# Attention units of equal key distance, early x loads with a running TensorE, norms spread by bf16 parts, and new planner lengths

## The edit

A unit now holds two key blocks for u > 0: key block u - 1 for the first query block of the pair and u + 1 for the second, which are at the same distance; unit 0 takes key blocks 0 and 1 for the second query block. The scores of a unit are four matmuls of 128 columns, one exponential covers the tile except in unit 0, and only the last unit of a head has the causal mask, in one matmul of 512 columns. GpSimd issues the x loads ahead of the load of the gate weights and of other fills, and TensorE runs 250 matmuls on a tile of ones before its first group. The diagonal tile is replaced by three bf16 parts of each norm, made by four small VectorE instructions, with twelve bf16 matmuls of 128 columns against the identity. The first two MLP weight slices are asked for after the last chunk's k and v groups, and its q and u groups, each slice behind its own. The lengths in the planner are new, and so the order on all engines.

```diff
+NWARM = 250
...
-UNITS = [(p, h, kb) for p in range(NC) for h in range(NH) for kb in range(4 * p + 3)]
+
+UNITS = [(p, h, u) for p in range(NC) for h in range(NH) for u in range(4 * p + 3)]
 UIDX = {u: n for n, u in enumerate(UNITS)}
 NU = len(UNITS)
 
 
-def is_last(n):
-    p, h, kb = UNITS[n]
-    return kb == 4 * p + 2
-
-
 def is_diag(n):
-    p, h, kb = UNITS[n]
-    return kb >= 4 * p + 1
+    p, h, u = UNITS[n]
+    return u == 4 * p + 2
+
+
+def key_blocks(n):
+
+    p, h, u = UNITS[n]
+    return (0, 1) if u == 0 else (u - 1, u + 1)
...
+def set_before(S):
+
+    if S >= 2:
+        return set_groups(S - 2)
+    return [g for g in groups_of(7) if g[0] in ("kv", "qu")[S]]
...
-        P.add("POOL", ("x", c), 1.2, 0.2, [fin(g) for g in groups_of(c - 2)] if c >= 2 else [])
+        P.add("POOL", ("x", c), 0.7, 0.2, [fin(g) for g in groups_of(c - 2)] if c >= 2 else [])
...
-    P.add("POOL", ("places", 0), 3.0, -0.5)
+        P.add("ACT", ("sg", c), 7.0, 1.6, [("W", c, cg) for cg in range(4)] + [("gev", c, i) for i in range(2)])
+        P.add("DVE", ("car", c), 0.3, 1, [("sc", c, cg) for cg in range(4)])
+        P.add("POOL", ("mx", c), 2.36, 1, [("sc", c, cg) for cg in range(4)] + [("sg", c)] + casts(WU))
+
+    P.add("POOL", ("places", 0), 3.0, 0.3, [("x", 1)])
...
-        P.add("PE", ("S", n), 0.36 if is_diag(n) else 0.25, 1, [("qp", i), ("kev", p if is_last(n) else kb // 4, h)] +
+        P.add("PE", ("S", n), 0.45 if is_diag(n) else 0.25, 1, [("qp", i)] +
+              [("kev", b // 4, h) for b in key_blocks(n)] +
               ([("ex", n - NS)] if n >= NS else []) + ([("S", n - 1)] if n else []))
-        us = 0.8 if is_last(n) or h == 0 else 0.613
+        us = 0.86 if u == 0 else 0.578
...
-            P.add("POOL", ("ws", S, part), 1.2, 0.2,
-                  [fin(g) for g in (set_groups(S - 2) if S >= 2 else groups_of(7))])
+            P.add("POOL", ("ws", S, part), 0.6, 0.2,
+                  [fin(g) for g in set_before(S)])
...
+            def spread(B, q):
+
+                for t in range(4):
+                    for x in range(3):
+                        ins = e.matmul(B[:, t * 128:(t + 1) * 128], lhsT=RP[:, q, x, t:t + 1].to_broadcast([128, 128]),
+                                       rhs=ident, start=(x == 0), stop=(x == 2))
+                return ins
...
-                    ins = e.matmul(B[:], lhsT=ones_f[:], rhs=D4[:].rearrange("p s t -> p (s t)"), start=True,
-                                   stop=True)
+                    ins = spread(B, g[1] % 2)
...
-                if is_last(n):
-                    w.wait_ge(s_kev, count["kev", p, h])
-                    for x in range(2):
-                        kT = K[:, p, h, (2 + x) * 128:(3 + x) * 128]
-                        for m in range(2):
-                            e.matmul(B[:, (2 * x + m) * 128:(2 * x + m + 1) * 128], lhsT=kT,
-                                     rhs=Qp[:, m * 256 + 128:(m + 1) * 256], start=(x == 0 and m == 0), stop=False)
-                    ins = e.matmul(B[:, 256:512], lhsT=ident, rhs=negm.unsqueeze(1).to_broadcast([128, 2, 128]),
-                                   start=False, stop=True)
-                else:
+                for x, kb in enumerate(key_blocks(n)):
                     w.wait_ge(s_kev, count["kev", kb // 4, h])
                     kT = K[:, kb // 4, h, kb % 4 * 128:(kb % 4 + 1) * 128]
                     for m in range(2):
-                        ins = e.matmul(B[:, m * 256:(m + 1) * 256], lhsT=kT, rhs=Qp[:, m * 256:(m + 1) * 256],
-                                       start=(m == 0), stop=(m == 1 and not is_diag(n)))
-                    if is_diag(n):
-                        ins = e.matmul(B[:].rearrange("p (m q) -> p m q", m=2)[:, :, 0:128], lhsT=ident,
-                                       rhs=negm.unsqueeze(1).to_broadcast([128, 2, 128]), start=False, stop=True)
+                        if u == 0:
+                            q0, c0 = m * 256 + 128, (2 * x + m) * 128
+                        else:
+                            q0 = c0 = m * 256 + x * 128
+                        ins = e.matmul(B[:, c0:c0 + 128], lhsT=kT, rhs=Qp[:, q0:q0 + 128],
+                                       start=(x == 0 and m == 0), stop=(x == 1 and m == 1 and not is_diag(n)))
+                if is_diag(n):
+                    ins = e.matmul(B[:], lhsT=ident, rhs=negm.unsqueeze(1).to_broadcast([128, 4, 128]), start=False,
+                                   stop=True)
...
-                for s in ([4 * p + 2, 4 * p + 3] if is_last(n) else [kb]):
-                    w.wait_ge(s_vea if v_on_act(s // 4) else s_ved, count["vev", s // 4, s % 4])
-                w.wait_ge(s_cpool, 4 if p >= 4 and kb >= 16 else 3)
-                if is_last(n):
-                    for m in range(2):
-                        for x in range(2):
-                            ins = e.matmul(O[:, m, 129:258], lhsT=Pt[:, (2 * x + m) * 128:(2 * x + m + 1) * 128],
-                                           rhs=V[:, 4 * p + 2 + x, h, :], start=False, stop=(x == 1))
-                else:
-                    for m in range(2):
-                        for b in range(2):
-                            ins = e.matmul(O[:, m, b * 129:(b + 1) * 129],
-                                           lhsT=Pt[:, m * 256 + b * 128:m * 256 + (b + 1) * 128], rhs=V[:, kb, h, :],
-                                           start=(kb == 0 and b == 0), stop=False)
+                for kb in key_blocks(n):
+                    w.wait_ge(s_vea if v_on_act(kb // 4) else s_ved, count["vev", kb // 4, kb % 4])
+                w.wait_ge(s_cpool, 4 if u >= 15 else 3)
+                for m in range(2):
+                    for x, kb in enumerate(key_blocks(n)):
+                        p0 = (2 * x + m) * 128 if u == 0 else m * 256 + x * 128
+                        o0 = 129 if u == 0 else x * 129
+                        ins = e.matmul(O[:, m, o0:o0 + 129], lhsT=Pt[:, p0:p0 + 128], rhs=V[:, kb, h, :],
+                                       start=(u == 0 and x == 0), stop=(x == 1 and is_diag(n)))
                 ins.then_inc(s_pv, 1)
 
+
+            w.wait_ge(s_cpool, 1)
+            for i in range(NWARM):
+                e.matmul(S[NS - 1][:, 0:128], lhsT=ones_bf[:], rhs=ones_bf[:], start=True, stop=True)
...
             def exps(n):
-                p, h, kb = UNITS[n]
+                p, h, u = UNITS[n]
                 B, Pt = S[n % NS], PT[n % NPT]
                 w.wait_ge(s_s, n + 1)
                 if n >= NPT:
                     w.wait_ge(s_pv, n - NPT + 1)
-                if is_last(n):
+                if u == 0:
                     for x in range(2):
-                        col = 30 + x if h == 0 else 32 * h + 30 + x
+                        col = 32 * h + 31 + x - (4 * p + 3)
                         ins = e.activation(out=Pt[:, x * 256:(x + 1) * 256], in_=B[:, x * 256:(x + 1) * 256],
                                            func=AF.Exp, bias=BT[:, col:col + 1], scale=0.125)
-                elif h == 0:
-                    Bm, Pm = (a[:].rearrange("p (m q) -> p m q", m=2) for a in (B, Pt))
-                    for b in range(2):
-                        col = 31 + kb - (4 * p + 1 + 2 * b)
-                        ins = e.activation(out=Pm[:, :, b * 128:(b + 1) * 128], in_=Bm[:, :, b * 128:(b + 1) * 128],
-                                           func=AF.Exp, bias=BT[:, col:col + 1], scale=0.125)
                 else:
-                    col = 32 * h + 28 + kb - 4 * p
+                    col = 32 * h + 31 + u - 1 - (4 * p + 1)
                     ins = e.activation(out=Pt[:], in_=B[:], func=AF.Exp, bias=BT[:, col:col + 1], scale=0.125)
...
-            e.tensor_copy(out=idf[:], in_=ident).then_inc(s_cdve, 1)
...
+            def parts(r, q):
+
+                step(e.tensor_copy(out=RP[:, q, 0, :], in_=r))
+                step(e.tensor_tensor(out=RD[:], in0=r, in1=RP[:, q, 0, :], op=ALU.subtract))
+                step(e.tensor_copy(out=RP[:, q, 1, :], in_=RD[:]))
+                return e.tensor_tensor(out=RP[:, q, 2, :], in0=RD[:], in1=RP[:, q, 1, :], op=ALU.subtract)
+
+            def norm_parts(c):
                 w.wait_ge(s_pw, count["pw", c])
-                w.wait_ge(s_cdve, 6)
                 if c:
-                    w.wait_ge(s_f, fpos["bc", c - 1])
-                e.tensor_tensor(out=D4[:], in0=idf[:].unsqueeze(1).to_broadcast([128, 4, 128]),
-                                in1=RS[:, c, :].unsqueeze(2).to_broadcast([128, 4, 128]), op=ALU.mult).then_inc(s_d4, 1)
+                    w.wait_ge(s_d4, count["d4", c - 1])
+                if c >= 2:
+                    w.wait_ge(s_f, fpos["bc", c - 2])
+                parts(RS[:, c, :], c % 2).then_inc(s_d4, 1)
...
-            e.dma_start(out=wgate_b[:], in_=wgate[:, :, :]).then_inc(d_gate, 16)
             e.memset(ones_bf[:], 1.0)
-            e.memset(ones_f[:], 1.0)
...
```

(82 more changed lines are left out.)

3 lines of the change are left out of this document (removed).

## What the kernel has to compute

```python
h = rmsnorm(x, norm_mix_g)                      # x: (4, 4096, 1024) float32
q, k, v, u, g = split(h @ w_in)                 # 512 columns each
s = einsum(q * d**-0.5, k) - slope[h] * (qpos - kpos)      # causal, two maps per head
p = softmax(s); p = p[map 0] - lam * p[map 1]
A = rmsnorm(p @ v, subln_g) * (1 - lambda_init)
R = rg_lru(conv4(u)) * gelu(g)
x = x + concat(A, R) @ w_out
x = x + relu(rmsnorm(x, norm_mlp_g) @ w_up)**2 @ w_down    # 1024 -> 4096 -> 1024
y = rmsnorm(x, final_g)
```

## Baseline

| quantity | before |
| --- | --- |
| time, median of 3 runs | 1170.91 us (1170.87 to 1172.4) |
| profiled execution, its own time | 1171.16 us |
| span of that execution, slowest of 8 cores | 1170.0 us (all cores 1165.0 to 1170.0) |
| PE busy | 1063.7 us, 91% |
| ACT busy | 639.4 us, 55% |
| DVE busy | 610.7 us, 52% |
| POOL busy | 233.8 us, 20% |
| mean granted TensorE clock, core 1 | 0.974 of full speed |

### Profiler output for the unedited kernel

How to read it: one execution, slowest core, us unless ns; L and a number is a source line. 1 busy time by engine, 2 the same in 40 slices (tenths; PEclk the granted TensorE clock), 3 DMA queues, 4 the chain that set the end, 5 groups by cost and what they waited for, 6 DMA issues and landing times.

```text
span 1170.0 us, 22554 instructions; the slowest of 8 cores (1165.0 to 1170.0 us)
## 1 busy us (share of the span) xinstructions
PE 1063.7 (91%) x7648; PEld 611.5 (52%) x7648; DVE 610.7 (52%) x1231; ACT 639.4 (55%) x1052; POOL 233.8 (20%) x254
## 2 busy tenths in 40 slices
PE   0788798889999999996999999999999899999994
PEld 0355455656667667675666644444444344444441
DVE  1268878796685767564222344343447243434435
ACT  1355967879798999989988721111222221211221
POOL 2122524434141242314111100000003200000000
PEclk9899899999999999998999999999999899999997
DMA  9702020202020200008500565444446635454403
GB/s 237 213 1 38 1 37 1 38 3 36 1 38 2 38 2 2 1 2 128 162 2 1 113 150 83 80 80 73 73 73 139 150 48 82 78 82 73 73 1 144
DMA packets 9615, 75.40 MB, mean 64 GB/s; under 512 B 1184, under 2 KB 1568, under 8 KB 1696
## 3 DMA queue, kind: packets, MB, share of 16 engines
q0 software_dynamic: 6480, 46.40, 25.3%
q1 hardware_dynamic: 3024, 27.56, 6.7%
HBM read 111.97 MB, written 8.39 MB: 103 GB/s over the span
## 4 chain that ended last, share of the span: by engine, by line
PE 79%; ACT 6%; issue 6%; DVE 5%; DMA 2%; POOL 1%; DVEq 0%; ACTq 0%; SPq 0%; POOLq 0%
PE F L600 52%; PE O L733 9%; PE S L708 8%; PE F L648 4%; DMA X<-xb 2%; ACT PT L827 1%; PE F L593 1%; PE F L654 1%; PE F L627 1%; DVE UC L997 1%; ACT W L804 1%; ACT PT L823 1%; DVE RI L1020 1%; ACT RI L793 1%; PE O L728 1%
## 5 line engine op out<-in xcount | busy, mean ns | idle before, releaser
L827 ACT ACTIVATE PT<-S,BT 128x512 bf16<-128x512 f32 x384 | 241.6, 701 | 32.0 <-PE S L708 28.9
L733 PE MATMUL O<-V,PT 128*128 128x129 bf16 x2048 | 200.4, 221 | 22.0 <-ACT PT L823 7.8
L708 PE MATMUL S<-QP,K 128*128 128x256 bf16 x1024 | 198.1, 277 | 1.0 <-DVE QP L1035 0.7
L733 PEld LDWEIGHTS O<-V,PT 128*128 128x128 bf16 x2048 | 147.9, 98 | 83.8 <-issue 58.7
L863 ACT ACTIVATE AM<-R 128x512 bf16<-128x512 f32 x64 | 40.2, 630 | 238.3 <-DVE R L1101 238.3
L600 PE MATMUL F<-X,WIN 128*128 128x512 bf16 x512 | 134.7, 396 | 33.3 <-DMA X<-xb 28.0
L1101 DVE SCALAR_TENSOR_TENSOR R<-F,RBM 128x512 f32<-128x512 f32 x128 | 88.5, 692 | 136.1 <-PE F L600 135.8
L600 PE MATMUL F<-AM,WS 128*128 128x512 bf16 x640 | 154.7, 380 | 0.6 <-DVE K L1109 0.3
L600 PE MATMUL F<-LM,WS 128*128 128x512 bf16 x640 | 155.1, 379 | 0.0
L600 PE MATMUL F<-HM,WS 128*128 128x512 bf16 x512 | 113.1, 379 | 0.0
L600 PE MATMUL F<-V,WS 128*128 128x512 bf16 x512 | 112.6, 382 | 0.0
(11 more groups left out here) (121 smaller groups left out, 1269.5 us busy)
## 6 DMA issues: line engine op xcount, KB each, us to landing
WS<-wml POOLq DMA_DIRECT2D x36, 1024.0 KB, 15.2
X<-xb POOLq DMA_DIRECT2D x8, 1024.0 KB, 10.5
K<-win SPq DMA_DIRECT2D x2, 2048.0 KB, 23.4
X<-xo SPq DMA_DIRECT2D x2, 2048.0 KB, 13.3
K<-xo SPq DMA_DIRECT2D x2, 2048.0 KB, 14.5
yT<-X SPq DMA_DIRECT2D x4, 1024.0 KB, 9.1
yT<-K SPq DMA_DIRECT2D x4, 1024.0 KB, 4.1
V<-win SPq DMA_DIRECT2D x1, 2048.0 KB, 24.0
```

The costliest lines, as they stand in the source:

```text
L708: ins = e.matmul(B[:, m * 256:(m + 1) * 256], lhsT=kT, rhs=Qp[:, m * 256:(m + 1) * 256], start=(m == 0), stop=(m == 1 and not is_diag(n)))
L733: ins = e.matmul(O[:, m, b * 129:(b + 1) * 129], lhsT=Pt[:, m * 256 + b * 128:m * 256 + (b + 1) * 128], rhs=V[:, kb, h, :], start=(kb == 0 ...
L827: ins = e.activation(out=Pt[:], in_=B[:], func=AF.Exp, bias=BT[:, col:col + 1], scale=0.125)
```

## Expected

The prediction took TensorE and ScalarE as both close to full in attention, ScalarE nearly but not wholly the limit. Gains of 12 + 6 + 3 + 3 = 24 us off 1170.9 gave 1147 us, range 1132 to 1161.

## Timing with the edit

Run time went up by 0.73%.

The kernel after takes 1181.03 us, median of 4 runs, against 1171.22 us for the kernel before on the same chip: a ratio of 1.0073, 95% interval 1.0059 to 1.0087. The change costs about 9 us where a gain of 24 us was forecast. "x us less than after" means the difference of two ratios times 1171 us.

What follows compares the result with a forecast made beforehand.

Steps and rivals of the forecast that it cites:

- 128 head-0 units with one exponential instead of two save ScalarE 21 us: Attention exponentials: a whole tile costs 0.63 us, a half 0.40 us, so ScalarE loses about 128 x 0.16 = 21 us.
- Of these, 12 us arrive at the end: Attention: ScalarE is nearly but not wholly the limit, so 12 us of its 21 us were counted as gain.
- nearly the limit: Attention, 300 to 350 us: PE busy 49.34 and ACT 46.50 of 50 us; ScalarE nearly but not wholly limits.
- Four score matmuls of 128 columns cost what two of 256 did: Attention scores: after such a foursome the next matmul starts 0.22 us later, the 2.4 GHz pace, so no loss.
- The way to slower that the forecast named: Attention: doubled weight loads of 512 units not hidden, 0.1 us each, 51 us, about 1198 us; slower had chance 0.07.
- x asked for 7 us sooner and PE kept running gain 6 us at the start: Kernel start: x issued some 7 us sooner and PE kept running before were counted as 6 us of a possible 10.
- The forecast's own warning: Kernel start: all weights still share the same DMA bandwidth, so only 6 us of a possible 10 were counted.
- PE kept running brings it up to speed: Kernel start: the first twelve matmuls, 0.44 us each at the 1.2 GHz level, improve; part of the 6 us.
- Norm spreads save 0.2 us each: Norms: sixteen spreads shrink from four passes of 512 columns to 1,536 columns, about 0.2 us each, 3 us in all.
- The first MLP slices, asked for earlier, and the new order fill 3 us of PE's 9.2 us hole at 500 to 550 us: 500 to 550 us, PE idle 9.2 us: earlier-requested MLP slices and the new order should fill about 3 us.

## Looking back

### Why the forecast of a gain was wrong

The forecast was 1147 us, 24 us less than before, with a range of 1132 to 1161; the kernel became 0.73% slower, about 9 us.

**The main cause** of the loss is the order of the instructions, not their work: the planner was told 0.578 us for an exponential over a whole tile. With 0.63 us (and 0.80 instead of 0.86 for a pair of halves) and nothing else changed, the kernel took 1167.4 us, a ratio of 0.9965 to the kernel before where the kernel after has 1.0073: 12.6 us less than after and 0.35% less than before. 0.578 us is near the pace of exponentials that follow one another undisturbed, and the mean share of one over the whole kernel is 320.5/512 = 0.626 us. These two fences show the undisturbed pace in the kernel after, from ACT's timeline: 24 in 14.15 us is 0.590 us each, 8 in 4.74 us is 0.593, with the last one's tail inside.

```profile
616.35 14.15 ACT L830 ACTIVATE PT<-S,BT 128x512 bf16<-128x512 f32 x24 [0.28 <-PE O L739]
```
```profile
560.03 4.74 ACT L830 ACTIVATE PT<-S,BT 128x512 bf16<-128x512 f32 x8 [0.68 <-PE S L718]
```

With the short length the planner let attention run further ahead of the projections. Twice between 300 and 400 us ScalarE then stood idle for 5.7 and 6.3 us before the first exponential of a new pair of query blocks, while PE did projections. The last chunk's RG-LRU result was mixed at 612 us instead of 558, the residual load and with it the evictions of the output projection waited for that, and only 13.7 us of MLP work instead of 31.6 lay under attention.

Where PE's time went can be counted: each matmul at its columns divided by 2.4 GHz (a float32 spread as four passes of 512 columns, 0.85 us, which fits the 1.02 us that one lasted near 663 us; the 250 matmuls on ones as nothing), and what is left of a stretch is lost. In us, from the PE timelines of the profiled executions:

| stretch | before | regrouped units alone | after | after, with lengths of 0.63 and 0.80 and x held back |
| --- | --- | --- | --- | --- |
| 0 to 100 us | 53.9 | 56.2 | 63.0 | 60.3 |
| 100 to 300 us | 46.8 | 42.9 | 43.2 | 33.6 |
| 300 to 500 us | 18.8 | 20.7 | 28.6 | 21.7 |
| 500 to 600 us | 23.5 | 24.1 | 12.4 | 21.1 |
| 600 to 700 us | 8.3 | 8.7 | 18.4 | 8.4 |
| whole, to the MLP's last matmul | 170.3 | 171.7 | 186.0 | 165.4 |

Against before, after lost 15.7 us more and had 3.4 us less work (977.3 against 980.7 us); that is the 12.2 us by which the MLP's last matmul ends later (1163.3 against 1151.1 us). It lost them at the start, between 300 and 500 us, and from 600 us on, where attention had PE to itself until the residual had landed. With the better lengths most of the last two is gone.

Step by step, as the forecast put it:

- *128 head-0 units with one exponential instead of two save ScalarE 21 us.* Right in size: ACT's busy time fell by 19.5 us, from 639.4 to 619.9.
- *Of these, 12 us arrive at the end.* This is the first step that failed. With the regrouped units alone on the kernel before, the time was 1172.1 us, a ratio of 1.0004 with an interval of 0.9993 to 1.0014: nothing arrives. That PE and ACT were both nearly full between 300 and 350 us was read as "nearly the limit". But PE has a fixed amount of work, and less work on ScalarE is worth only what it takes off PE's lost time, which stayed the same (170.3 and 171.7 us). Attention is also the stage under which PE hides the start of the MLP. It ended 14.7 us sooner, and 13.7 us of MLP work was no longer under it: the last mix of RG-LRU and gate, which the residual load waits for, started at 585.8 us instead of 558.3. The units changed the planner's order too, and whether they gain anything in an order made for them, with the length of 0.63 us alone, was not tried.
- *Four score matmuls of 128 columns cost what two of 256 did.* Right: in the kernel after, the next matmul starts 0.23 us after the first of four, and the units alone cost 0.0004 in the ratio. The way to slower that the forecast named (51 us from exposed weight loads) did not happen.
- *x asked for 7 us sooner and PE kept running gain 6 us at the start.* Wrong in sign. The early x transfers slowed the others, and among them the k weights, which the first matmul also needs: a constant of 1 KB landed 19.0 us after its issue instead of 6.1, the first weight cast began at 29.4 us instead of 14.5, and the first projection matmul at 31.9 instead of 28.0. With x held back until the constants had landed and all else as after, the kernel took 1176.0 us, 3.6 us less in the ratio; with the exponentials' lengths mended too, the same edit was worth 4.7 us. That gives back 2.9 of the 9.1 us that PE lost more up to 100 us (60.1 against 63.0, before 53.9); the rest of these is open. The forecast's own warning, that all weights share the same DMA bandwidth, was not taken to its end: the first matmul needs x and the k weights, so moving one ahead of the other helps only if the other is not the later one afterwards.
- *PE kept running brings it up to speed.* In both kernels the first twelve matmuls took 5.28 us, 0.44 us each, 1.2 GHz. The 250 matmuls on ones ended at 18.1 us and PE then idled 13.8 us; the granted clock was 0.52 from 20 to 30 us and 0.50 from 31.9 to 37 us. (In the kernel before the row from 28 to 33 us says 1.00 at the same pace, so there it doesn't tell the pace.) With x held back PE idled 10.2 us and the pace was again 0.44 us. So the 250 matmuls brought the first projections nothing.
- *Norm spreads save 0.2 us each.* The PE side came out: 12 bf16 matmuls near 664 us took 0.83 us where the float32 spread had taken 1.02, and 1.44 instead of 2.05 us at the low clock near 44 us. But VectorE's part grew: one instruction of 1.06 us (38.07 to 39.13) became four that span 41.91 to 43.72 us, 1.8 us. No run took this part alone.
- *The first MLP slices, asked for earlier, and the new order fill 3 us of PE's 9.2 us hole at 500 to 550 us.* This is the step that cost most: the new order was counted as part of a gain of 3 us, and with the exponentials' two lengths mended the kernel took 12.6 us less. The hole itself did shrink as forecast: PE waited 3.0 us instead of 7.2 while ScalarE worked on the last chunk's gates, since the weights of the output projection were there. But the three PSUM banks hold only three groups, and the residual they are evicted with was asked for at 615.3 us and waited for, so until 629 us PE had next to nothing but attention. The forecast didn't ask what the new lengths would do to the rest of the order.

What the loss is made of, in ratios to before: units 0.0004, early x 0.0031 to 0.0040, the exponentials' planner lengths 0.0108 to 0.0117; and with the last two undone the kernel stands at 0.9925, so the rest of the change (norm spreads, earlier MLP slices, matmuls on ones, the other lengths, and 0.63 us for an exponential where the kernel with the units alone had 0.613) is worth about 0.0079 or 9 us of gain beside the units. How that divides was not tried. What also stays open is how the length works: 0.59 us left 58% of the loss, where in proportion to the error 75% were expected, and with it both the error and the lateness of the last projections (593.0 us in after, 562.0 with 0.59, 540.5 with 0.63) had shrunk, so the runs don't separate them.

The Trainium skill, "ScalarE: Activation LUTs", section "What ACT_TABLE_LOAD costs", gives about 280 ns + 0.833 ns per element for an ACTIVATE with one pointer operand, 706 ns for 512 elements. The trace agrees as to the duration of one, 707 ns, but instructions overlap, and their pace here was 590 ns. The planner's number is near such a pace, while in the kernel as a whole one took 626 ns of ScalarE's time.

### What to carry to other kernels

In a static order made from a cost table, a length is an instruction to the scheduler. Here a number near the pace of back-to-back repeats was the wrong one for a piece that runs mixed with others, and about the busy time divided by count over the whole kernel served better. Before counting a relieved engine's time as gain, ask which later work the stage was hiding, and whether the chain that releases that work ends sooner too. And at the start, list what the first matmul needs and in which order it lands; here a load put first pushed back the others.

### What the runs showed of the hardware that was not expected

A transfer of 1 KB can take long when a large one of another queue is in front: the last constant landed 19.0 us after its issue with 2 x 1,024 KB of x (float32 in HBM, bf16 in SBUF) asked for 0.8 us before it, and 3.5 us after its issue with x held back. A 2 MB load of weights issued at 2.9 us could be used at 29.4 and at 14.7 us.

The Trainium skill, "DMA: Bandwidth & Descriptors", section "Queues, rings and completion order", says that each DMA engine takes turns between the rings that have work, a packet at a time. That a small load is slowed by a large one of another ring agrees with the 19.0 against 3.5 us; the turns themselves no run here shows.

Exponentials over half tiles have a pace of their own: 26 of them took 9.61 us in the kernel before, 0.37 us each, so that a pair costs 0.74 us where a whole tile costs 0.59.

```profile
570.92 9.61 ACT L823 ACTIVATE PT<-S,BT 128x256 bf16<-128x256 f32 x26 [0.53 <-PE S L708]
```

A second instruction adds 0.15 us, although one half lasts 513 ns and a whole 707 ns. For 128 units that is 19 us, which is what ScalarE's busy time fell by.
